# Router with moving tokens, and an expert gather that reads modulated tokens

### What does this kernel compute?

```python
h = rmsnorm(x, norm_gains[layer, 2]) * (1.0 + sc2) + sh2
...
def moe_swiglu(h, w_router, w_gate, w_up, w_down):
    xf = h.reshape(b * l, d)
    logits = (xf @ w_router).astype(jnp.float32)
    top_val, top_idx = lax.top_k(logits, TOP_K)
    probs = jax.nn.softmax(top_val, axis=-1)
    combine = jnp.sum(jax.nn.one_hot(top_idx, N_EXPERTS, dtype=jnp.float32) * probs[..., None], axis=1)
    out = jnp.zeros_like(xf)
    for e in range(N_EXPERTS):
        out = out + combine[:, e:e + 1].astype(xf.dtype) * swiglu(xf, w_gate[e], w_up[e], w_down[e])
```

### Which lines change?

The router's operands change places: the router weights are loaded and the tokens (hraw, unsplit) move, which gives logits with the experts on partitions; these are copied out and transposed. hTh and hTl are transposed back to token order (eight banks, "natural") into xnh and xnl, so that the gather yields modulated tokens; ScalarE and VectorE split them straight out of PSUM. For an expert with many tokens, the gather for the next one moves ahead of the last down product.

```diff
+    NATURAL_BANKS = (4, 5, 0, 1, 6, 7, 4, 5)
...
             job(2, "route", l)
+            for n, bank_no in enumerate(NATURAL_BANKS):
+                job(bank_no, "natural", n)
+            job(2, "route_turned", l)
             job(2, "count", l)
...
+        lgT = rot[:, :, :].rearrange("p a b -> p (a b)")[0:E, 0:T]
...
+                if name == "moe":
+                    pe.wait_ge(sig_done, count(un, NCH, NCH))
+                    gather(e + 1, 0)
                 down(NCH - 1)
...
                 last_down()
-                pe.wait_ge(xraw_ready, 2 * e + 4)
+                pe.wait_ge(xg_ready, e + 2)
...
                     wait_free(pe, "route", l)
+                    for k in range(KD):
+                        wait_read(pe, "hT", l, k // 2)
+                        last = mm(bank("route", l)[0:E, 0:T], wroute[:, k, :], hraw[:, k // 2, (k % 2) * T:(k % 2 + 1) * T], k == 0, k == KD - 1)
+                    last.then_inc(full_of("route", l), 1)
+
+                    def natural(n):
+
+                        t, part, half = n // 4, n // 2 % 2, n % 2
+                        src = (hTh, hTl)[part]
+                        pe.wait_ge((hT_high, hT_low)[part], 4 * (2 * l + 1) + 4)
+                        wait_free(pe, "natural", n)
+                        for i in range(4):
+                            last = pe.transpose(bank("natural", n)[:, i * P:(i + 1) * P], src[:, 4 * half + i, t * P:(t + 1) * P].bitcast(F32), ident)
+                        last.then_inc(full_of("natural", n), 1)
+
+                    natural(0)
+                    natural(1)
+                    wait_read(pe, "route", l)
+                    wait_free(pe, "route_turned", l)
                     for t in range(TT):
-                        for k in range(KD):
-                            wait_h(l, 1, k)
-                            for i, h in enumerate(tokens(k, slice(t * P, (t + 1) * P))):
-                                last = mm(bank("route", l)[:, t * E:(t + 1) * E], h.bitcast(F32), wroute[:, k, :], k == 0 and i == 0, k == KD - 1 and i == 1)
-                    last.then_inc(full_of("route", l), 1)
+                        last = pe.transpose(bank("route_turned", l)[:, t * E:(t + 1) * E], lgT[:, t * P:(t + 1) * P], ident[0:E, 0:E])
+                    last.then_inc(full_of("route_turned", l), 1)
+                    for n in range(2, 8):
+                        natural(n)
                     pe.wait_ge(picked_done, 1)
...
-                    pe.wait_ge(xn_low, TT)
+                    for n in range(8):
+                        wait_read(pe, "natural", n)
                     gather(0, 0)
...
                             unit("moe", e)
-                            gather(e + 1, 0)
                             pe.wait_ge(full[7], e + MOE_FIRST[7] + 1)
...
-            def gathered_raw(e, b0):
+            def gathered_high(e, b0):
 
                 act.wait_ge(gathered, e + 1)
-                for k in range(KD):
-                    last = act.activation(xraw[:, k * P:(k + 1) * P], ps[:, b0 + k // 4, (k % 4) * P:(k % 4 + 1) * P], ACT.Identity,
-                                          scale=modc[:, 1, 3, k:k + 1], bias=modc[:, 1, 2, k:k + 1])
-                    if k % 4 == 3:
-                        last.then_inc(xraw_ready, 1)
-
-            def gathered_high(e):
-
                 for half in range(2):
-                    act.wait_ge(xraw_ready, 2 * e + half + 1)
-                    act.activation(xgh[:, 4 * half:4 * half + 4, :].rearrange("p k s -> p (k s)"), xraw[:, half * 512:(half + 1) * 512], ACT.Copy)\
-                       .then_inc(xg_high, 1)
+                    act.activation(xgh[:, 4 * half:4 * half + 4, :].rearrange("p k s -> p (k s)"), ps[:, b0 + half, :], ACT.Copy).then_inc(xg_high, 1)
...
-                    if few and (kind, ch, h) == ("gate", GATHER_AT + 1, 0):
-                        gathered_raw(e + 1, 4)
                     if few and (kind, ch, h) == ("up", NCH - 1, 1):
                         act.wait_ge(up_used, count(un, 2 * NCH, 2 * NCH))
-                        gathered_high(e + 1)
+                        gathered_high(e + 1, 4)
+                    if name == "moe" and not few and (kind, ch, h) == ("down", NCH - 1, 0):
+                        gathered_high(e + 1, 0)
...
                 modulate("hT", l, 1)
+                if l == 1:
+                    for n in range(8):
+                        t, part, half = n // 4, n // 2 % 2, n % 2
+                        copy_out(("natural", n), (xnh, xnl)[part][:, t, 512 * half:512 * half + 512], bank("natural", n))
                 high_after(("out", l, 3))
                 high_part(SPLITS[SPLITS.index(("out", l, 3)) + LEAD])
...
-                    for t in range(TT):
-                        act.activation(xnh[:, t, :], xn[:, t, :], ACT.Copy).then_inc(xn_high, 1)
                     act.wait_ge(route_d, 1)
                     act.activation(rsm[:, 5, 0:TT], rsm[:, 4, 0:TT], ACT.Exp).then_inc(route_e, 1)
 
-                    gathered_raw(0, 0)
-                    gathered_high(0)
+                    gathered_high(0, 0)
...
                 wait_full(dve, "route", 1)
+                dve.tensor_copy(lgT, bank("route", 1)[0:E, 0:T]).then_inc(free_of("route", 1), 1)
+                wait_read(dve, "route", 1)
+                wait_full(dve, "route_turned", 1)
                 lgt = rsm[:, 0, :]
-                dve.tensor_copy(lgt, bank("route", 1)[:, 0:TT * E]).then_inc(free_of("route", 1), 1)
-                wait_read(dve, "route", 1)
+                dve.tensor_copy(lgt, bank("route_turned", 1)[:, 0:TT * E]).then_inc(free_of("route_turned", 1), 1)
+                wait_read(dve, "route_turned", 1)
...
-                    last = dve.tensor_tensor(h[1], xraw[:, half * 512:(half + 1) * 512], h[0].bitcast(F32), ALU.subtract)
+                    last = dve.tensor_tensor(h[1], ps[:, b0 + half, :], h[0].bitcast(F32), ALU.subtract)
...
-                    for t in range(TT):
-                        dve.wait_ge(xn_high, t + 1)
-                        dve.tensor_tensor(xnl[:, t, :], xn[:, t, :], xnh[:, t, :].bitcast(F32), ALU.subtract).then_inc(xn_low, 1)
...
                             low_moe(17, e)
+                            gathered_low(e + 1, 0)
                             low_next(e, 0, 1)
-                            gathered_low(e + 1)
```

More of the change, by code:

```diff
@@ L306, in build_trunk @@
         resid = big[:, 2 * D:4 * D].rearrange("p (t d) -> p t d", t=TT)
-        xraw = big[:, 5 * D:6 * D]
         hraw = big[:, 4 * D:6 * D].rearrange("p (j n) -> p j n", j=4)
@@ L445, in build_trunk @@
         few_turned = sem("few_hidden_turned")
-        xraw_ready = sem("gathered_tokens_unsplit")
         xg_high = sem("gathered_tokens_high_parts")
@@ L450, in build_trunk @@
         few_yg = sem("few_result_split")
-        xn_high = sem("normed_x_high_parts")
-        xn_low = sem("normed_x_low_parts")
         v_chain = sem("vector_chain")
@@ L1491, in _ @@
                             walk("moe", e)
-                            gathered_raw(e + 1, 0)
-                            gathered_high(e + 1)
                             stand_in(act, [(few_high, 2)])
@@ L1805, in low_next, with gathered_low @@
                         low_moe(i, e + 1)
-            def gathered_low(e):
+            def gathered_low(e, b0):
                 for half in range(2):
@@ L1957, in _ @@
                     select(0)
-                    gathered_low(0)
+                    gathered_low(0, 0)
                     low_moe(2, 0)
@@ L2010, in _ @@
                             hidden_low(un, 2, few=True)
-                            gathered_low(e + 1)
+                            gathered_low(e + 1, 4)
                             low_next(e, 0)
```

### What does the profiler show before the change?

One profiled execution on the slowest core, in us unless ns is written; L12 is line 12 of the kernel. 1 busy time (PEld: TensorE's weight loads), 2 busy tenths in 40 slices (PEclk: granted clock), 3 DMA queues, 4 the chain that ended last, 5 costly groups with the idle time before them and its releaser, 6 DMA issues.

```text
span 1342.7 us, 17844 instructions
## 1 busy us (share of the span) xinstructions
PE 1157.1 (86%) x6966; PEld 1031.7 (77%) x6967; DVE 835.6 (62%) x934; ACT 661.2 (49%) x715; POOL 224.0 (17%) x58
## 2 busy tenths in 40 slices
PE   2599887969898898599898966999979999999996
PEld 1589777758887787499897746789968887887885
DVE  5895627554575666651612553674456879779796
ACT  2425465132223233433566144574346878778774
POOL 0457344110000000446544110000000000000000
PEclk8689888988898988789999985899989999999998
DMA  9787355163676667544523060685548989889892
GB/s 347 248 310 241 119 201 190 47 219 140 259 248 248 217 230 274 166 157 126 154 97 110 32 219 1 237 289 171 187 154 281 332 312 332 308 311 345 303 327 86
DMA packets 142171, 287.85 MB, mean 214 GB/s; under 512 B 9988, under 2 KB 69532, under 8 KB 141852
## 3 DMA queue, kind: packets, MB, share of 16 engines
q1 hardware_dynamic: 138572, 284.55, 61.1%
q10 hardware_dynamic: 3232, 1.33, 0.4%
q0 software_dynamic: 304, 1.05, 0.3%
HBM read 285.86 MB, written 1.05 MB: 214 GB/s over the span
## 4 chain that ended last, share of the span: by engine, by line
PE 58%; DVE 16%; DMA 15%; ACT 6%; issue 5%; SPq 1%; POOL 0%; DVEq 0%; ACTq 0%
PE ps L737 56%; DMA ring<-in_w_gate_moe 4%; DVE wl L572 2%; DMA ring<-in_w_up_dense 2%; DMA ring<-in_w_in 2%; DVE acc L1577 2%; DMA ring<-in_w_down_dense 2%; DMA ring<-in_w_gate_dense 2%; ACT wh L1264 2%; DMA ring<-in_w_ada 1%; DVE xn L1633 1%; DVE top L1632 1%; DVE big L1692 1%; DVE x L1713 1%; DVE xn L1626 1%
## 5 line engine op out<-in xcount | busy, mean ns | idle before, releaser
L1264 ACT ACTIVATE wh<-ring 128x2048 fp32r<-128x2048 f32 (+2 forms) x138 | 252.3, 1834 | 283.4 <-DMA ring<-in_w_in 71.7
L572 POOL TENSOR_TENSOR wl<-ring,wh 128x2048 fp32r<-128x2048 f32 (+1 forms) x48 | 218.1, 4549 | 560.5 <-ACT wh L1264 560.4
L737 PE MATMUL ps<-hTh,wl 128*128 128x256 f32 x976 | 279.5, 286 | 0.0
L572 DVE TENSOR_TENSOR wl<-ring,wh 128x2048 fp32r<-128x2048 f32 (+1 forms) x90 | 193.1, 2168 | 100.4 <-ACT wh L1264 100.1
L572 DVE TENSOR_TENSOR wl<-ring,whx 128x2048 fp32r<-128x2048 f32 (+2 forms) x90 | 186.2, 2096 | 61.7 <-ACT whx L1264 61.7
L737 PE MATMUL ps<-hTh,wh 128*128 128x256 f32 x760 | 220.2, 290 | 3.4 <-DVE hTl L1557 2.0
L737 PE MATMUL ps<-hTl,wh 128*128 128x256 f32 x760 | 217.0, 286 | 0.0
L737 PEld LDWEIGHTS ps<-hTh,wl 128*128 128x128 f32 x976 | 193.2, 198 | 0.0
L1264 ACT ACTIVATE whx<-ring 128x2048 fp32r<-128x2048 f32 (+2 forms) x90 | 153.9, 1722 | 54.6 <-DMA ring<-in_w_gate_dense 39.8
L737 PEld LDWEIGHTS ps<-hTh,wh 128*128 128x128 f32 x760 | 148.6, 196 | 7.5 <-issue 6.8
L737 PEld LDWEIGHTS ps<-hTl,wh 128*128 128x128 f32 x760 | 148.5, 195 | 0.1
(11 more groups left out here) (243 smaller groups left out, 2059.6 us busy)
## 6 DMA issues: line engine op xcount, KB each, us to landing
ring<-in_w_ada SPq DMA_DIRECT2D x48, 1024.0 KB, 7.2
ring<-in_w_down_moe SPq DMA_DIRECT2D x40, 1024.0 KB, 5.0
ring<-in_w_in SPq DMA_DIRECT2D x38, 1024.0 KB, 5.6
ring<-in_w_gate_moe SPq DMA_DIRECT2D x32, 1024.0 KB, 7.4
ring<-in_w_up_moe SPq DMA_DIRECT2D x32, 1024.0 KB, 6.3
ring<-in_w_gate_moe SPq DMA_DIRECT2D x16, 768.0 KB, 4.5
ring<-in_w_up_moe SPq DMA_DIRECT2D x16, 768.0 KB, 4.5
ring<-in_w_down_dense SPq DMA_DIRECT2D x10, 1024.0 KB, 7.4
```

The source lines that it names most:

```text
L572: eng.tensor_tensor(low_of(key)[:, a:b], ring[:, slot(key), a:b], high_of(key)[:, a:b].bitcast(F32), ALU.subtract)\
L737: return pe.matmul(o, a, b, start=start, stop=stop, **kw)
L1264: act.activation(high_of(key), ring[:, slot(key), 0:width(key)], ACT.Copy).then_inc(high, 1)
```

### How long did it take before?

| what | value |
|---|---|
| median of 3 runs | 1334.74 us (1328.5 to 1337.35) |
| the profiled execution's own time | 1344.86 us |
| its span in the trace | 1342.7 us, granted clock 0.912 |
| busy, share of the span: TensorE matmul, weight load | 86%, 77% |
| busy: VectorE, ScalarE, GpSimd | 62%, 49%, 17% |
| HBM read | 285.86 MB, 214 GB/s over the span |
| chain that ended last: TensorE, VectorE, DMA, ScalarE, issue | 58%, 16%, 15%, 6%, 5% |

### What was expected?

In each of the three places touched, something other than the removed work was taken to set the pace. The sum was 1334.7 - 2.5 (router) - 1 (earlier gather) = about 1331 us, with few-token experts about 0; range 1323 to 1338.

### What happened to the run time?

Slower: a run takes 0.52% more time than it did.

| | median | range | runs |
|---|---|---|---|
| before | 1337.35 us | 1328.5 to 1344.92 | 15 |
| after | 1344.05 us | 1336.53 to 1352.73 | 15 |

The ratio is 1.0052, with a 95% interval of 1.003 to 1.0075: slower by about 7 us. The span of the profiled execution after is 1334.4 us, less than the 1342.7 us of the one before, though the medians stand the other way round. Up to the last turning (transposing) of xn, the products just ahead of the router, both programs do the same work, and that point comes at 799.5 us in the profile before and at 788.6 us in the one after. The loop over the experts itself begins later, at 836.2 us in the profile before.

The account below looks back on a forecast made before the run.

Parts of the forecast that it names:

- The router saves 1 to 4 us: Router up to the first gather: shorter products and dropped modulations, against new transposes and copies, save 1 to 4 us net.
- The eight wide products: Router on TensorE: 8 products of 256 columns, 0.43 us each at full clock, 0.85 at half, about 7 us together.
- the turned logits: Router: the logits should reach VectorE about 5 us earlier.
- ScalarE's queue: Ahead of the exponential: ScalarE copies eight banks (0.6 us each) before two weight conversions, and the exponential waits behind both.
- The selection: End of the router: put at 823 to 826 us, where it is at 824.1 in the kernel before.
- The 32 new transposes: Router on TensorE: 0.2 us each, 7 us of transposes in all, set against the shorter logit products.
- The modulations that went away: After the first gather: the modulations ahead of xgh, 2.9 us, go away, while the gather stays 7.1 us.
- A full clock before the gather would bring 1325 us: Faster side: wide operands give TensorE full clock before the gather, about 3.5 us off it, more off the first expert: 1325.
- The earlier gather saves 0 to 2 us: Behind the many-token expert: moving the next gather ahead saves 0 to 2 us, not the chain's 4.7.
- The 8.5 us in which TensorE stood: Behind the many-token expert's gather: TensorE's gap of 8.5 us is taken as mostly a branch and its instructions.
- The experts with few tokens gain about 0: Seven few-token experts, 54 to 55 us each: the chain waits for weights, 3.7 us of modulations have slack; gain about 0.
- The way to the slower side: Router: ScalarE's queue before the exponential plus 7 us of transposes before the count products delay selection 4 to 5 us: about 1338.

### Why was the prediction wrong?

**The main cause of the outcome.** The shorter router moved all later TensorE code by 16 instructions, and the loop over the experts then had to fetch more of its own code, in blocks of 16 KB. TensorE stood 7.05 us at the entry of the first expert, where it stood 4.45 us before, and a gap of 4.8 us was new ahead of the fourth expert; from the last transposing of xn on, the instruction queue brought 19 packets of code (20 in a second profile) where it brought 15. With the loop moved back by 16 idle semaphore increments and nothing else changed, the kernel took 1336.04 us where the unmoved one took 1346.28 us in the same session: 10.2 us, more than the whole loss against the kernel before (1339.95 us). The other direction holds too: the kernel before, its loop moved by 240 increments to the changed kernel's place within the blocks, took 1.0047 of its time (1.0014 to 1.0081). Smaller, but against the purpose of the edit, was the earlier gather: put back behind the last down product, with the loop still moved by 16, it gave 1330.99 us, 5 us less, with intervals that overlap a little.

The forecast was 1331 us. It started from 1334.74 us, the median of three runs; fifteen gave 1337.35, so 2.6 of the 13 us of the miss lie in that base. Of the rest, by the profiles: the place of the code cost 10.3 us and had no term; the earlier gather lost about 3 us where a gain of 1 was taken; the router and the split out of PSUM saved 7.3 us where 2.5 were taken.

**Point by point**, in us from the last turning of xn (its transposing, just ahead of the router) to the end of the kernel. sel is the 0/1 matrix that picks an expert's tokens; its turning opens each pass of the loop. The sums are of one profile each, a second profile of the changed kernel against the one before; at the end stands the kernel with the loop moved by 16 increments ahead of the first gather.

| stretch | before | changed | difference | loop moved by 16 |
|---|---|---|---|---|
| to the turning of sel for expert 1 | 36.6 | 29.3 | -7.3 | 29.3 |
| from there to expert 1's first product | 5.1 | 8.5 | +3.4 | 5.1 |
| expert 1 | 56.4 | 55.2 | -1.2 | 55.1 |
| expert 2 (many tokens), to expert 3's first product | 106.1 | 107.4 | +1.3 | 109.1 |
| expert 3, to expert 4's first product | 55.5 | 62.5 | +7.0 | 57.2 |
| the rest | 283.5 | 284.4 | +0.9 | 281.2 |
| sum | 543.2 | 547.3 | +4.1 | 537.0 |

- *The router saves 1 to 4 us.* The mechanism was right and the size too small: 7.3 us were saved ahead of the first expert. The eight wide products took 3.6 us, at a granted clock of 1.00, where I had estimated about 7 us at the lower level (the old router ran at 0.54). They ended about 11 us earlier, and the turned logits were there 9.7 us earlier, not 5. As forecast, ScalarE's queue then set the selection: two conversions of 1.8 us and a table load of 1.28 us stand in the chain ahead of the exponential, and TensorE idled 7.5 us. The selection came 4.5 us earlier, where I had put it between 1 us earlier and 2 us later. The 32 new transposes, priced at 7 us, took about 4 (8 of them 1.09 us); some of ScalarE's copies of them stand in the chain ahead of the two conversions. The modulations that went away gave the other 2.8 us, as read.
- *A full clock before the gather would bring 1325 us.* It was full in the router but had fallen to 0.50 again by the gather, after the wait for the exponential; the gather took 7.08 us, as before, so that gain didn't come.
- *The earlier gather saves 0 to 2 us.* The 8.5 us in which TensorE stood behind the many-token expert were read as mostly a jump and its instructions, and that was right in the main: packets of code come in that gap, and nothing that the edit took away shortened it. What I missed is that the late gather's 32 products (3.7 us) are covered: from the end of the last down product to the next turning of sel, 12.0 us passed before with the gather in it, and 11.5 to 12.0 us after without it (lines below). The packets of the jump out of this expert (994.5, 998.2 and 998.4 us before; 979.5, 982.7 and 983.1 after) begin 3.8 to 4.5 us behind the last down product in every kernel, with the gather in between or not, and a gather there had ended before the first of them. So it runs ahead of these fetches and not during them; what TensorE's queue does in these 4 us when there is no gather isn't shown. Moved ahead, the gather is no longer covered. So the term had the wrong sign in the traces: with the loop moved by 16, the stretch from the second to the third expert's first product took 109.1 us with the early gather and 106.3 with the late one, and with the loop moved by 186 it took 106.9 and 105.5.
- *The experts with few tokens gain about 0.* The removed modulations indeed gave nothing there that can be seen, and later experts took about 54 us in both. But I had priced only work and waits in this stretch: the step that failed is the sum itself, which had no term for where the code falls. In it stand the 3.4 us at the first entry and most of the 7.0 us of the third expert. Of the latter, 4.9 us are one gap; what the other 2 are wasn't tried (the granted clock over this expert was 0.94, and 0.97 before).
- *The way to the slower side* was named as a late selection, 1338 us. The selection came early; the slower time had another cause.

The last down product of the many-token expert and what follows it, before and then after:

```profile
989.96 0.39 PE L737 MATMUL ps<-whx,hidl 128*128 128x512 f32 x1
990.19 0.22 PE L737 MATMUL ps<-sel,xnh 128*128 128x128 f32 x1
...
1002.38 0.69 PE L1212 MATMUL ps<-cst,sel 128*128 128x128 f32 x2 [8.51 <-issue]
```

```profile
975.14 0.39 PE L738 MATMUL ps<-whx,hidl 128*128 128x512 f32 x1
...
987.00 0.68 PE L1235 MATMUL ps<-cst,sel 128*128 128x128 f32 x2 [11.47 <-issue]
```

**What stays open.** The stretch from the last turning of xn explains 2.6 and 4.1 us in two profiles of the changed kernel, while its medians are 6.7 and 6.3 us over those of before; one profile each can't say whether the rest is scatter. Moved by only 4 instructions, at the start of the kernel, the changed kernel kept its number of packets (53), its stretch (545.5 us) and the gap ahead of the fourth expert (5.5 us), but the gap at the first expert was 4.0 us, and the time was 0.9993 of the kernel before, the same as with 16 at the start, which I can't explain. So the two gaps don't hang on one and the same condition, the exact place of the block boundary isn't shown, and the weight of the time rests on the one pair run side by side (1346.28 and 1336.04 us). No run put a few increments ahead of the gather as a check on that pair. The 692 matmuls of the many-token expert took 93.6 to 93.9 us in some kernels, the changed one among them, and 95.4 to 96.2 in the others, with the loop at either place among both; the cause wasn't tried. Which blocks stay at hand isn't settled either: with the whole loop in eight blocks by my count (moved by 186), the jump back out of the many-token expert still fetched three packets.

The same section of the Trainium skill ("Runtime: NRT & Kernel Launch", "Instruction fetch mechanics") gives TensorE room for 2048 instructions, which is eight blocks. The run with the loop of 1989 instructions inside eight blocks doesn't bear out that a loop of this size stays in it: it fetched three packets at the jump back, and TensorE stood 11.7 us.

### What carries over to other kernels?

In a kernel with runtime loops and branches, compare the packets of the instruction queue and the idle time labelled "issue" at loop heads and branch entries before you judge an edit: adding or removing a few instructions ahead of a loop moves its place in the 16 KB blocks, here worth about 10 us of the trace in either direction. To tell such an effect from the edit's own, shift the loop with idle instructions in an existing wait and measure both, side by side. And ask of work that ends just before a gap whether the gap would grow by its length without it: here 3.7 us of gather stood in front of a jump almost for free, and moved ahead to shorten a chain they cost about 3 us.

### What did the runs show of the hardware?

- A jump with code packets beside it stopped TensorE for 4.0 to 5.5 us (4.45 us at the first expert of the kernel before). At the first expert it was 6.8 to 7.8 us in four profiles with the loop at the changed kernel's place, and 4.0 to 4.5 in the seven others. From the last product of the many-token expert to the loop's head it was 11.2 to 12 us in the changed kernel and its variants with the early gather, with three packets of 16384 bytes (979.5, 982.7 and 983.1 us) in between. Each packet itself took 0.9 to 2.2 us.
- From the fifth expert on, no code was fetched in any of these kernels: a loop over the head and the branch for few tokens, which by count fills three or four blocks beside the head's own, kept itself at hand.
- Where TensorE had nothing else to do, a semaphore increment on its queue took 0.156 us (a gap of 37.4 us for 241, 29.0 us for 187).
- Eight f32 products with 8 weight columns and 256 moving columns took 3.6 us at a granted clock of 1.00, where 32 with 128 weight columns and 8 moving ones took 13.0 us, at a granted clock of 0.54.
